# Tokens by phase in a conformer layer: stepped reads of TensorE's moving operand in place of strided writes and strided residuals

## The edit

The norm ahead of layer 1 writes `h` in token order, as all other norms do, and `h_out` and `h_in` are gone. pw1 reads its moving operand in phase order: a step of 4 elements (8 bytes) between columns, in runs of 64. pw2 reads `zsT` in token order: the innermost dimension is the phase, 4 columns that lie 512 elements (1,024 bytes) apart. PSUM then holds token order, and one contiguous residual of 512 columns takes the place of two of 256; the counts on `s_cres` go from two to one per bank.

```diff
-        def h_out(r, tb, c):
-
-            dst = h[:, c, tb * TB:(tb + 1) * TB]
-            return dst.rearrange("p (s q u) -> p s u q", s=2, q=4) if r == 2 else dst
-
-        def h_in(r, tmp):
-            return tmp.rearrange("p (s u q) -> p s u q", s=2, q=4) if r == 2 else tmp
...
                                                w1[:, k, 256 * gate + cc * 128:256 * gate + (cc + 1) * 128],
-                                               h[:, k, tb * TB:(tb + 1) * TB], start=(k == 0), stop=(k == NCH - 1))
+                                               h[:, k, tb * TB:(tb + 1) * TB].rearrange("p (s u q) -> p s q u", s=2, q=4),
+                                               start=(k == 0), stop=(k == NCH - 1))
...
                         if v >= 4:
-                            w.wait_ge(s_cres, 2 * (v - 3))
+                            w.wait_ge(s_cres, v - 3)
                         for k in range(NCH):
                             mm = pe.matmul(ps[:, v % 4, :], w2[oc // 4][:, k, (oc % 4) * 128:(oc % 4 + 1) * 128],
-                                           zsT[k][:, :, tb * 128:(tb + 1) * 128], start=(k == 0), stop=(k == NCH - 1))
+                                           zsT[k][:, :, tb * 128:(tb + 1) * 128].rearrange("p q (s u) -> p s u q", s=2),
+                                         start=(k == 0), stop=(k == NCH - 1))
...
-                act.activation(out=h_out(r, tb, c), in_=h_in(r, tmps[i % 3]), func=AF.Identity,
+                act.activation(out=h[:, c, tb * TB:(tb + 1) * TB], in_=tmps[i % 3], func=AF.Identity,
...
-                    dve.tensor_scalar(out=h_out(r, tb, c), in0=h_in(r, tmps[i % 3]),
+                    dve.tensor_scalar(out=h[:, c, tb * TB:(tb + 1) * TB], in0=tmps[i % 3],
...
-                        for s2 in range(2):
-                            x = xs(oc, tb)[:, 256 * s2:256 * s2 + 256].rearrange("p (u q) -> p q u", q=4)
-                            y = ps[:, v % 4, :].rearrange("p (q s u) -> p s q u", q=4, s=2)[:, s2]
-                            dve.scalar_tensor_tensor(out=x, in0=y, scalar=mod[:, l, 16 + oc:17 + oc], in1=x, op0=ALU.mult,
-                                                     op1=ALU.add).then_inc(s_cres, 1)
+                        dve.scalar_tensor_tensor(out=xs(oc, tb), in0=ps[:, v % 4, :], scalar=mod[:, l, 16 + oc:17 + oc],
+                                                 in1=xs(oc, tb), op0=ALU.mult, op1=ALU.add).then_inc(s_cres, 1)
```

More of the change, by code:

```diff
@@ L772, in square @@
                 elif r == 3:
-                    w.wait_ge(s_cres, 2 * (tb * NCH + c + 1))
+                    w.wait_ge(s_cres, tb * NCH + c + 1)
                 elif r != 5:
```

## The program it belongs to

```python
def _conformer_conv(h, w_pw1, b_pw1, dw_w, dw_b, ln_g, ln_b, w_pw2, b_pw2):
    val, gate = jnp.split(h @ w_pw1 + b_pw1, 2, axis=-1)
    z = val * jax.nn.sigmoid(gate)
    z = _dwconv_centred(z, dw_w, dw_b)          # 31 taps along the tokens
    z = jax.nn.silu(_layernorm(z, ln_g, ln_b))
    return z @ w_pw2 + b_pw2
...
h = _modulate(x, sh1, sc1)                       # RMSNorm(x) * (1 + scale) + shift
x = x + g1 * _conformer_conv(h, ...)
```

## The kernel as it stood

| what | value |
|---|---|
| median of 3 runs | 3815.7 us (3809.38 to 3869.21) |
| profiled execution, its own time | 3812.22 us |
| its span on the slowest core (core 3) | 3810.6 us |
| spans of the 8 cores | 3782.1 to 3810.6 us |
| granted TensorE clock, mean by core | 0.921 to 0.931 |
| PE busy | 3162.8 us (83%) |
| DVE busy | 2001.6 us (53%) |
| ACT busy | 1575.0 us (41%) |
| chain that ended last, PE's share | 72% |

### One profiled run, no edit

One profiled execution on the slowest core, in us unless ns is written; L12 is line 12 of the kernel. 1 busy time (PEld: TensorE's weight loads), 2 busy tenths in 40 slices (PEclk: granted clock), 3 DMA queues, 4 the chain that ended last, 5 costly groups with the idle time before them and its releaser, 6 DMA issues.

```text
span 3810.6 us, 46157 instructions; the slowest of 8 cores (3782.1 to 3810.6 us)
## 1 busy us (share of the span) xinstructions
PE 3162.8 (83%) x16384; PEld 1457.5 (38%) x16384; DVE 2001.6 (53%) x2590; ACT 1575.0 (41%) x1925; POOL 175.9 (5%) x217
## 2 busy tenths in 40 slices
PE   1566599999899189999788887999997565899998
PEld 0222234444344034444354543444443222344443
DVE  1677753434736474444645453644446678654445
ACT  2677641221624341122366666411224777522113
POOL 1010000000000000000100000000000000000000
PEclk8788779999999599999999999999998787899999
DMA  9151346442431145533523343355325010422122
GB/s 194 21 67 23 68 88 88 68 59 40 51 71 24 44 61 77 74 56 38 71 64 68 77 83 79 52 77 82 56 33 123 8 26 12 112 45 34 33 45 89
DMA packets 231599, 236.40 MB, mean 62 GB/s; under 512 B 38608, under 2 KB 190800, under 8 KB 230864
## 3 DMA queue, kind: packets, MB, share of 16 engines
q0 software_dynamic: 173392, 157.30, 30.1%
q1 hardware_dynamic: 57984, 76.15, 6.3%
HBM read 344.43 MB, written 37.36 MB: 100 GB/s over the span
## 4 chain that ended last, share of the span: by engine, by line
PE 72%; DVE 10%; ACT 8%; issue 4%; DMA 3%; SPq 2%; DVEq 0%; ACTq 0%; POOLq 0%
PE ps L720 23%; PE ps L733 23%; DVE scr L1068 3%; PE ps L474 3%; PE ps L488 3%; PE ps L560 3%; PE ps L535 3%; PE ps L651 2%; PE ps L622 2%; SPq L1554 2%; PE ps L666 2%; DVE ps L1264 2%; PE ps L574 2%; DVE scr L1030 2%; DMA scr<-w_mod 1%
## 5 line engine op out<-in xcount | busy, mean ns | idle before, releaser
L720 PE MATMUL ps<-h,wr 128*128 128x512 bf16 x4096 | 910.2, 384 | 26.2 <-ACT scr L977 26.0
L733 PE MATMUL ps<-scr,wr 128*128 128x512 bf16 x4096 | 889.1, 379 | 1.9 <-DVE xT L1361 1.9
L977 ACT ACTIVATE scr<-ps 128x512 f32<-128x512 f32 x512 | 305.4, 598 | 1271.3 <-PE ps L720 1264.5
L1353 DVE TENSOR_TENSOR scr<-scr 128x512 bf16<-128x512 f32 x512 | 353.9, 693 | 559.3 <-ACT scr L977 559.3
L1361 DVE SCALAR_TENSOR_TENSOR xT<-ps,mod,xT 128x512 f32<-128x512 f32 x512 | 386.1, 754 | 450.2 <-PE ps L733 450.1
L720 PEld LDWEIGHTS ps<-h,wr 128*128 128x128 bf16 x4096 | 402.4, 99 | 518.3 <-issue 71.3
L733 PEld LDWEIGHTS ps<-scr,wr 128*128 128x128 bf16 x4096 | 399.8, 98 | 483.8 <-issue 3.3
L474 PE MATMUL ps<-scr,wr 128*128 128x512 bf16 x512 | 173.7, 500 | 247.3 <-ACT xT L831 128.4
L780 ACT ACTIVATE h<-xT 128x512 bf16<-128x512 f32 x256 | 160.6, 638 | 269.8 <-DVE xT L1361 118.3
L939 ACT ACTIVATE scr<-ps 128x1024 bf16<-128x1024 f32 (+1 forms) x160 | 154.0, 984 | 166.3 <-DVE ps L1264 123.9
L831 ACT ACTIVATE xT<-ps,hbias 128x1024 f32<-128x1024 f32 x128 | 139.5, 1115 | 146.3 <-PE ps L474 146.0
(11 more groups left out here) (126 smaller groups left out, 2940.3 us busy)
## 6 DMA issues: line engine op xcount, KB each, us to landing
wr<-w_ff POOLq DMA_DIRECT2D x64, 1024.0 KB, 14.3
scr<-w_mod POOLq DMA_DIRECT2D x48, 1024.0 KB, 22.9
xT<-xin SPq DMA_DIRECT2D x4, 2048.0 KB, 34.3
wr<-lru_w_in POOLq DMA_DIRECT2D x16, 512.0 KB, 20.2
k_out<-scr SPq DMA_DIRECT2D x32, 256.0 KB, 4.5
v_out<-scr SPq DMA_DIRECT2D x32, 256.0 KB, 2.4
x_scr<-xT SPq DMA_DIRECT2D x4, 2048.0 KB, 8.7
y_out<-scr SPq DMA_DIRECT2D x32, 256.0 KB, 2.3
```

The source lines that it names most:

```text
L720: mm = pe.matmul(ps[:, (v - 1) % 3, :], w1[c // 4][:, k, (c % 4) * 128:(c % 4 + 1) * 128], h[:, k, tb * TB:(tb + 1) * TB], start=(k == 0), ...
L733: mm = pe.matmul(ps[:, 3 + (v - 1) % 3, :], w2[k // 4][:, k % 4, oc * 128:(oc + 1) * 128], hid[:, k, tb * TB:(tb + 1) * TB], start=(k == 0 ...
L977: act.activation(out=rl[(v - 1) % 3], in_=ps[:, (v - 1) % 3, :], func=AF.Relu).then_inc(s_relu, 1)
L1353: dve.tensor_tensor(out=hid[:, c, tb * TB:(tb + 1) * TB], in0=q, in1=q, op=ALU.mult).then_inc(s_hid, 1)
```

## Forecast, written ahead of the run

The prediction took layer 1's path through the norm, pw1 and pw2 to carry the change, with TensorE's stepped reads costing on it: 3815.7 - 14.5 + 50 = 3851 us, stated as 3848, range 3786 to 3900.

## On the chip

Run time went up by 7.1%.

The changed kernel takes 4106.33 us (median of 4 runs, 4088.06 to 4231.35); the kernel before took 3815.52 us on the same chip. The ratio is 1.0711, 95% interval 1.0658 to 1.0765: slower by about 271 us (251 to 292 by the interval), with all of the interval above the predicted range. The ratio is taken from the runs in the faster of two states that the chip shows, and the run of 4231.35 us is not among them.

The account below looks back on a forecast made before the run.

Parts of the forecast that it names:

- Which way it goes: Whole kernel: 3848 us against 3815.7 before; within 2% given 0.82, slower by over 2% 0.16, faster by over 2% 0.02.
- What the removal is worth: Layer 1: contiguous norm writes save some 14.5 us, one residual at pw2 at most 5 or 6, about 20 us alone.
- The comparison with the boundary into layer 2: Norm ahead of pw1: 90.7 us into layer 1 against about 76 into layer 2, where the norm was already contiguous.
- The first product "as unchanged": pw1 in layer 1: reading every fourth bf16, 8 bytes apart, was taken to leave its 0.22 us per matmul unchanged.
- this case (110 us more, 3961 us in all): pw1 doubles too: 512 x 0.216 = 110 us on top, 3961 us; chance one in eight.
- The second product "at twice its time": pw2 in layer 1: 1,024-byte jumps double its time, 256 x 0.216 = 55 us more, 5 of them hiding the residual's gain.
- The clock: Experiments' rival at pw2: stepped reads cost twice at full clock, the 0.50 clock another factor of two; no chance given.

## Looking back

### Why the prediction was wrong

The main cause of the measured outcome is the stepped read of TensorE's moving operand. With the first product's step of 8 bytes a 512-column matmul takes 0.454 us in place of 0.220; with the second product's jump of 1,024 bytes at every column it takes 0.863 us in place of 0.216. With the first product's step alone (and the contiguous norm) the kernel took 1.0261 of the time before, with the second's alone (and the single residual) 1.0436; the two, 100 and 166 us, add up to 266 of the 271 us of the whole change.

- **Which way it goes.** The forecast was a small loss, 3848 us with 3900 as the upper bound; 4106.33 us were measured. The direction was right, the size of the added cost wrong: 50 us net were forecast for the two stepped reads and 14.5 gained (a sum of 3851 us, stated as 3848). A loss of more than 2% had been given 0.16.
- **What the removal is worth: right.** The forecast was 14.5 us at the norm and at most 5 or 6 at the second product, 20 in all. With both reads contiguous and the rest as changed, the ratio was 0.9943, 22 us, and the trace had 15.0 and 3.5 us in the two places. The comparison with the boundary into layer 2, where the norm was written contiguously already, carried this term.
- **The first product "as unchanged": the step that failed most clearly.** It was assumed that 8 bytes between bf16 columns are free. No row of TensorE stood behind that. They cost a factor of 2.1, with the granted clock at 1.00 and no wait: 232 us for 512 matmuls where 512 at the pace before need 112; with the norm's gain taken off, the stretch grew by 102 us. The prediction named this case (110 us more, 3961 us in all) but gave it one chance in eight; even that sum stayed 145 us short, for the reason that follows.
- **The second product "at twice its time": right in kind, mis-sized.** It was sized by a VectorE residual with elements 16 bytes apart, which took nearly double per element. TensorE needs four times the time: 55 us more were forecast, the stretch grew by 163, and no case of the prediction had a factor of four. VectorE's price for a step (1.7 times per element) was not TensorE's (4 times per column).
- **What the price goes by.** In a run that gave each of eight column chunks another pattern, a matmul took 0.226 us at a step of 4 bytes, 0.452 at 8, 0.900 at 16, 0.857 at 64, 0.864 at jumps of 256 bytes, but 0.438 with pairs of neighbouring columns and 0.221 with runs of four between such jumps. A column costs about 1.7 ns where every column opens a new 16 bytes, half of that with two columns from each, and four suffice for full speed (three were not tried). The Trainium skill (SBUF — State Buffer, "Door 1: The DMA port swizzle") says that at least two hits in a 16-byte line give full bandwidth, and that bf16 can be stepped by up to eight elements for free. The size of the line agrees with the ladder; the threshold does not: two hits ran at half speed and only four at full, and the step of eight elements (16 bytes) ran at a quarter, and here the measurement decides.
- **The clock is not a cause.** The second product ran at a granted clock of 0.54 after the change, against 0.98 before. In a run whose second product took contiguous and jumping reads in turn, the clock was 0.50 over the first 96 matmuls (1.27 us per pair) and 1.00 after them, and there a pair still took 1.08 us, which is 0.864 + 0.216; with a jumping read at the first product's 0.45 us it would have taken 0.67. Nor did the slow reads begin with a slow clock: in the run with a pattern for each chunk, where the step went from 8 to 16 bytes the spacing went to 0.90 us at once, at a clock of 1.00, and the clock fell to 0.50 after it. It costs a little beside it: eight statistics matmuls between the slow ones took 2.8 us in place of 1.73.

Two things stay open. Why the step of 16 bytes (0.900 us) is a little slower than steps of 64 bytes or jumps of 256 (0.857 and 0.864) was not looked into; the same few per cent lie between the steps of 4 and 8 bytes (0.226 and 0.452) and the runs of four and pairs with jumps (0.221 and 0.438). And a layout that keeps four neighbouring columns together, so that the contiguous norm's 20 us could be had without the reads' price, was not tried.

### What to carry to other kernels

Before a reordering is moved into TensorE's moving read, count the columns that the read takes from each 16 bytes: with four bf16 columns or more per visit it ran at full speed here, with two at half, with one at a quarter. A moving operand is read again for every block of output columns (here 16 times in the first product, 8 in the second), while the write that lays it out happens once, so a slow strided write (2.80 us on ScalarE per 512 columns, 0.80 contiguous) was cheap against it: all of them together held the path up by 15 us, and the reads by more than 260. And the two stages here, bound by TensorE's matmuls, had no slack for a per-column price (PE was busy throughout), so an assumption that a read is free there has to be backed by a row of that engine, not of another one.

### What the runs showed of the hardware that was not expected

- TensorE's busy share did not show the slow reads: PE was busy for 232.6 of 233 us and 230 of 230 us in them; only the time per matmul told (mean record 633 and 1040 ns against 388 and 385).
- The granted clock fell during the slowest reads though PE was recorded busy throughout. With a pattern for each chunk, matmuls of 0.86 to 0.90 us followed ones of 0.45, and the clock went from 1.00 to 0.50 and stayed there from 1069 to 1233 us. Matmuls of 0.45 us ran at 1.00 for 233 us in the changed kernel's first product; in the second product of the run with patterns they began at 0.50, and the clock was 0.97 from 4 us after their start.
- The time of the slow read was the same at both clock levels: 0.864 us for 512 columns with jumps of 256 bytes at 0.50, and 0.864 with jumps of 1,024 bytes at 1.00.
- A scattered bf16 write cost ScalarE 3.5 times and VectorE 2.9 times a contiguous one: the norm's writes of 512 columns with neighbours 128 bytes apart took 2.80 us on ScalarE and 1.58 on VectorE in the mean, against 0.80 and 0.55 contiguous.
